# The slot table of a mixture of experts: first 256 rows of each expert summed on chip, later positions scattered to DRAM

### Which function is being tuned?

```python
def hierarchical_moe(xn, w_rg, b_rg, w_re, b_re, w1, w3, w2):
    ...
    top_v, top_i = lax.top_k(e_in_group, MOE_TOPK)
    gate = p_g * jax.nn.softmax(top_v, axis=-1)
    expert = g_idx[:, None].astype(jnp.int32) * EXPERTS_PER_GROUP + top_i.astype(jnp.int32)
    ...
    buf_tok = jnp.zeros((P,), jnp.int32).at[dest_sorted].set(tok_flat[order])
    ...
    def block_ffn(args):
        tok, e = args
        xb = xt[tok]
        hb = jax.nn.silu(xb @ w1[e]) * (xb @ w3[e])
        return hb @ w2[e]
    ...
    y = jnp.einsum('nk,nkd->nd', gate.astype(xt.dtype), y_assign)
```

### What was edited?

A position below 256 is split into its row within a half block (0 to 127) and a column for half and expert (0 to 63). For each group, `route2` builds one-hot arrays of both, and TensorE multiplies them: one half of the product holds the token's place in its chunk, the other the number of its chunk and choice, plus one. VectorE sums the four groups in `sacc`, and `slot_rows` decodes the sum into `slots`; an entry of zero marks a row that nobody uses. Only positions of 256 and more keep a destination within `tab`; all others get one beyond its bound, which the scatter skips. GpSimd gathers the first rows once `slots` is ready; the last group's scatters stand behind the fourth block's weights, and it waits for all scatters ahead of the second block's work, in front of the fetches of the overflow entries. SyncE no longer reads the table.

```diff
@@ -254,6 +254,16 @@
                 tile128 = sb(pb, "tile128", [128, 8])
                 tile256 = sb(pb, "tile256", [128, 8])
                 destf = sb(pb, "destf", [128, 8])
+                iota128 = sb(pb, "iota128", [128, 128])
+                vtab = sb(pb, "vtab", [128, 2, NCH])
+                posm = sb(pb, "posm", [128, 8])
+                ecol = sb(pb, "ecol", [128, 8])
+                ohp = sb(pb, "ohp", [128, 8, 128], BF16)
+                ohe = sb(pb, "ohe", [128, 8, 64], BF16)
+                ohv = sb(pb, "ohv", [128, 8, 2, 64], BF16)
+                sacc = sb(pb, "sacc", [128, 128])
+                sdst = sb(pb, "sdst", [128, 64])
+                sfar = sb(pb, "sfar", [128, 64])
 
             wring = sbn(pbc, "wring", 4, [128, 3, 4096], BF16)
             pc = ExitStack()
@@ -342,6 +352,8 @@
         x1_st = sems("x1_st", 2)
         rows_in = sems("rows_in", 4)
         ob_st = sems("ob_st", 3)
+        oh_rdy, slot_ps, slot_v = z_rdy, zT_ps, yb_mix
+        OH0, SP0, SV0 = 4 * (NS - PS), 4 * (NS - PS), 8 * (NS - PS)
         gath_in = sems("gath_in", 4)
         y_st = sems("y_st", 3)
         xTf_in = sems("xTf_in", 2)
@@ -780,6 +792,8 @@
                         pe.wait_ge(x3T_rdy, 4 * c)
                         if counted:
                             pe.wait_ge(cnt_rdy, 2 * counted)
+                        if c >= 4:
+                            pe.wait_ge(slot_v, SV0 + (c - 2) // 2)
                     for kc in range(8):
                         ins = pe.matmul(banks[half][:], lhsT=aT[:, kc, i * 128:(i + 1) * 128],
                                         rhs=Wxo[:, kc, half * 512:(half + 1) * 512], start=kc == 0, stop=kc == 7)
@@ -820,11 +834,22 @@
                     ins = pe.matmul(banks[1][:, 128:128 + NE], lhsT=onesb[:], rhs=mskb[:, j, :], start=j == 0, stop=j == 3)
                 ins.then_inc(cnt_ps, 1)
 
+            def slot_table(g):
+                pe.wait_ge(oh_rdy, OH0 + g + 1)
+                if g < 3:
+                    pe.wait_ge(x3T_rdy, 4 * min(2 * g + 4, NP))
+                for kc in range(8):
+                    ins = pe.matmul(banks[1][:, 256:384], lhsT=ohp[:, kc, :], rhs=ohv[:, kc, :, :].rearrange("p a b -> p (a b)"),
+                                    start=kc == 0, stop=kc == 7)
+                ins.then_inc(slot_ps, 1)
+
             for r in range(NP + 4):
                 a, b, c = r, r - 1, r - 2
                 counted = (r - 3) // 2 if r >= 5 else 0
                 if r >= 5 and r % 2:
                     counts(counted - 1)
+                if r >= 6 and r % 2 == 0:
+                    slot_table((r - 6) // 2)
                 if a < NP:
                     x_T(a, 0)
                     x_T(a, 1)
@@ -845,6 +870,7 @@
                     router(c)
                 if 0 <= b < NP:
                     attend(b)
+            slot_table(3)
 
 
             def rows_T(n):
@@ -1720,6 +1746,10 @@
             dve.tensor_scalar(out=tokf[:], in0=biota[:, 0:NCH], scalar1=128.0, scalar2=pidx[:, 0:1], op0=ALU.mult,
                               op1=ALU.add).then_inc(picked_v, 1)
             dve.wait_ge(picked_v, 5)
+            dve.tensor_copy(out=iota128[:, 0:64], in_=biota[:])
+            dve.tensor_scalar(out=iota128[:, 64:128], in0=biota[:], scalar1=64.0, scalar2=None, op0=ALU.add)
+            for k in range(2):
+                dve.tensor_scalar(out=vtab[:, k, :], in0=biota[:, 0:NCH], scalar1=16.0 * k + 1.0, scalar2=None, op0=ALU.add)
             for k in range(2):
                 dve.tensor_copy(out=rec[:, :, k, 0:1].rearrange("p a b -> p (a b)"), in_=tokf[:]).then_inc(picked_v, 1)
                 dve.tensor_scalar(out=rec[:, :, k, 1:2].rearrange("p a b -> p (a b)"), in0=tokf[:],
@@ -1853,19 +1883,57 @@
                                          in_=sel[:].rearrange("p v c e -> p (v c) e"), axis=AX.X, op=ALU.add))
                 dve.tensor_copy(out=gate2[:, :, 4 * g:4 * g + 4], in_=picked[:, 4:6, :])
                 pos = picked[:, 0:2, :].rearrange("p k c -> p (k c)")
+                twoe = picked[:, 2:4, :].rearrange("p k c -> p (k c)")
                 rstep_(dve.tensor_tensor(out=over[:], in0=pos.unsqueeze(2).to_broadcast([128, 8, 16]),
                                          in1=thr[:].unsqueeze(1).to_broadcast([128, 8, 16]), op=ALU.is_ge))
                 dve.tensor_reduce(out=tile128[:], in_=over[:], axis=AX.X, op=ALU.add)
-                dve.tensor_reduce(out=tile256[:], in_=over[:].rearrange("p k (a b) -> p k a b", b=2)[:, :, :, 1:2],
-                                  axis=AX.XY, op=ALU.add)
-                rstep_(dve.scalar_tensor_tensor(out=destf[:], in0=pos, scalar=512.0,
-                                                in1=picked[:, 2:4, :].rearrange("p k c -> p (k c)"),
-                                                op0=ALU.mult, op1=ALU.add))
+                rstep_(dve.tensor_reduce(out=tile256[:], in_=over[:].rearrange("p k (a b) -> p k a b", b=2)[:, :, :, 1:2],
+                                         axis=AX.XY, op=ALU.add))
+                if g:
+                    dve.wait_ge(slot_ps, SP0 + g)
+                dve.scalar_tensor_tensor(out=posm[:], in0=tile128[:], scalar=-128.0, in1=pos, op0=ALU.mult, op1=ALU.add)
+                rstep_(dve.tensor_tensor(out=ecol[:], in0=tile128[:], in1=twoe, op=ALU.add))
+                rstep_(dve.scalar_tensor_tensor(out=ecol[:], in0=tile256[:], scalar=128.0, in1=ecol[:], op0=ALU.mult, op1=ALU.add))
+                rstep_(dve.tensor_tensor(out=ohe[:], in0=ecol[:].unsqueeze(2).to_broadcast([128, 8, 64]),
+                                         in1=biota[:].unsqueeze(1).to_broadcast([128, 8, 64]), op=ALU.is_equal))
+                dve.tensor_tensor(out=ohp[:], in0=posm[:].unsqueeze(2).to_broadcast([128, 8, 128]),
+                                  in1=iota128[:].unsqueeze(1).to_broadcast([128, 8, 128]), op=ALU.is_equal)
+                dve.tensor_scalar(out=ohv[:, :, 0, :], in0=ohe[:], scalar1=pidx[:, 0:1], scalar2=None, op0=ALU.mult)
+                for k in range(2):
+                    ins = dve.tensor_tensor(out=ohv[:, 4 * k:4 * k + 4, 1, :], in0=ohe[:, 4 * k:4 * k + 4, :],
+                                            in1=vtab[:, k, 4 * g:4 * g + 4].unsqueeze(2).to_broadcast([128, 4, 64]),
+                                            op=ALU.mult)
+                ins.then_inc(oh_rdy, 1)
+                rstep_(dve.scalar_tensor_tensor(out=destf[:], in0=pos, scalar=512.0, in1=twoe, op0=ALU.mult, op1=ALU.add))
                 rstep_(dve.scalar_tensor_tensor(out=destf[:], in0=tile256[:], scalar=62.0, in1=destf[:], op0=ALU.mult,
                                                 op1=ALU.add))
-                dve.scalar_tensor_tensor(out=desti[:, :, 4 * g:4 * g + 4], in0=tile128[:].rearrange("p (k c) -> p k c", k=2),
-                                         scalar=-65535.0, in1=destf[:].rearrange("p (k c) -> p k c", k=2), op0=ALU.mult,
-                                         op1=ALU.add).then_inc(picked_v, 1)
+                rstep_(dve.scalar_tensor_tensor(out=destf[:], in0=tile128[:], scalar=-65535.0, in1=destf[:], op0=ALU.mult,
+                                                op1=ALU.add))
+                rstep_(dve.tensor_scalar(out=tile128[:], in0=tile256[:], scalar1=0.5, scalar2=float(4 * FAR), op0=ALU.is_lt,
+                                         op1=ALU.mult))
+                dve.tensor_tensor(out=desti[:, :, 4 * g:4 * g + 4], in0=tile128[:].rearrange("p (k c) -> p k c", k=2),
+                                  in1=destf[:].rearrange("p (k c) -> p k c", k=2), op=ALU.add).then_inc(picked_v, 1)
+
+            def add_slots(g):
+                dve.wait_ge(slot_ps, SP0 + g + 1)
+                if g:
+                    dve.wait_ge(slot_v, SV0 + g)
+                    dve.tensor_tensor(out=sacc[:], in0=banks[1][:, 256:384], in1=sacc[:], op=ALU.add).then_inc(slot_v, 1)
+                else:
+                    dve.tensor_copy(out=sacc[:], in_=banks[1][:, 256:384]).then_inc(slot_v, 1)
+
+            def slot_rows():
+                place, chunk = sacc[:, 0:64], sacc[:, 64:128]
+                dve.wait_ge(slot_v, SV0 + 4)
+                dve.scalar_tensor_tensor(out=sdst[:], in0=chunk, scalar=128.0, in1=place, op0=ALU.mult, op1=ALU.add)
+                rstep_(dve.tensor_scalar(out=sfar[:], in0=chunk, scalar1=0.5, scalar2=float(FAR), op0=ALU.is_lt, op1=ALU.mult))
+                rstep_(dve.scalar_tensor_tensor(out=sdst[:], in0=sdst[:], scalar=-128.0, in1=sfar[:], op0=ALU.add, op1=ALU.add))
+                both = slots[:].rearrange("p e t r -> p (e t) r")
+                dve.tensor_copy(out=both[:, :, 1:2].rearrange("p a b -> p (a b)"), in_=sdst[:])
+                rstep_(dve.tensor_scalar(out=sfar[:], in0=sdst[:], scalar1=float(NCH * 128), scalar2=float(-NCH * 128),
+                                         op0=ALU.is_ge, op1=ALU.mult))
```

(24 more changed lines are left out.)

### What does the profiler show before the change?

How to read it: one execution, slowest core, us unless ns; L and a number is a source line. 1 busy time by engine, 2 the same in 40 slices (tenths; PEclk the granted TensorE clock), 3 DMA queues, 4 the chain that set the end, 5 groups by cost and what they waited for, 6 DMA issues and landing times.

```text
span 2563.8 us, 42923 instructions; the slowest of 8 cores (2531.9 to 2563.8 us)
## 1 busy us (share of the span) xinstructions
PE 1945.7 (76%) x12696; PEld 1161.9 (45%) x12696; DVE 1245.9 (49%) x2532; ACT 1133.8 (44%) x2043; POOL 785.3 (31%) x964
## 2 busy tenths in 40 slices
PE   1789999899778878878862688742878888888760
PEld 0345554444333333334431576531655655556540
DVE  0566676677577478478570556560111111111128
ACT  1676767676545545445531655411322222222223
POOL 3434444441311512411310000152444533443410
PEclk9899999999998999999996888865989998999985
DMA  8698667743323523514317421085989898889959
GB/s 183 166 181 156 140 147 159 181 149 132 132 83 120 185 83 116 178 70 136 128 66 167 142 74 58 18 136 72 171 150 166 177 168 172 162 182 175 182 149 333
DMA packets 129602, 368.34 MB, mean 144 GB/s; under 512 B 34647, under 2 KB 53463, under 8 KB 107488
## 3 DMA queue, kind: packets, MB, share of 16 engines
q0 software_dynamic: 67824, 157.46, 35.0%
q1 hardware_dynamic: 47728, 166.18, 19.8%
q10 hardware_dynamic: 13824, 41.95, 5.0%
HBM read 568.88 MB, written 90.73 MB: 257 GB/s over the span
## 4 chain that ended last, share of the span: by engine, by line
PE 39%; DMA 23%; DVE 17%; issue 11%; ACT 6%; POOL 1%; SPq 1%; DVEq 1%; ACTq 1%; another core or an unknown queue 0%; POOLq 0%
DMA obuf<-s_ob,s_slots 12%; PE bank L516 9%; PE bank L496 6%; PE bank L871 6%; DVE s_cacc L1497 5%; PE bank L884 5%; PE bank L784 2%; DMA s_xTs<-xT_seq 2%; DMA s_xt<-xseq 2%; PE bank L732 2%; DMA tab<-s_rec,s_desti 2%; DMA s_wring<-obuf 2%; DVE s_Cm L1515 2%; PE bank L595 2%; PE bank L807 1%
## 5 line engine op out<-in xcount | busy, mean ns | idle before, releaser
L1497 DVE SCALAR_TENSOR_TENSOR s_cacc<-s_pre,s_convw,s_cacc 128x512 f32<-128x512 f32 x480 | 375.6, 783 | 37.0 <-DVE s_cacc L1497 2.3
L516 PE MATMUL bank<-s_wsb,s_xTb 128*128 128x512 bf16 x1536 | 365.8, 388 | 11.1 <-DVE s_tt L1530 6.9
L871 PE MATMUL bank<-s_xbT,s_wring 128*128 128x256 bf16 x3008 | 338.6, 274 | 1.4 <-ACT s_xbT L1310 1.4
L871 PEld LDWEIGHTS bank<-s_xbT,s_wring 128*128 128x128 bf16 x3008 | 295.6, 98 | 46.8 <-issue 1.7
L1955 DVE COPY s_ob<-bank 128x512 f32<-128x512 f32 x94 | 65.0, 691 | 445.6 <-DMA obuf<-s_ob,s_slots 269.9
L2019 POOL TENSOR_SCALAR s_xTb<-s_xTs,s_gmix 128x512 bf16<-128x512 f32 x128 | 209.2, 1638 | 177.4 <-DMA s_xTs<-xT_seq 172.2
L884 PE MATMUL bank<-s_wring,s_hgT 128*128 128x512 bf16 x752 | 208.2, 424 | 66.5 <-DVE s_hgT L1946 63.2
L516 PEld LDWEIGHTS bank<-s_wsb,s_xTb 128*128 128x128 bf16 x1536 | 146.4, 99 | 176.4 <-issue 27.1
L1327 ACT COPY s_ob<-bank 128x512 f32<-128x512 f32 x94 | 55.4, 590 | 380.0 <-DMA obuf<-s_ob,s_slots 298.8
L516 PE MATMUL bank<-s_Wv,s_xTb 128*128 128x512 bf16 x768 | 186.1, 386 | 14.6 <-DVE s_pre L1487 10.1
L496 PE MATMUL bank<-s_xTb,s_Wk 128*128 128x512 bf16 x768 | 195.0, 400 | 1.3 <-ACT s_mnT L1106 1.3
(11 more groups left out here) (276 smaller groups left out, 3289.2 us busy)
## 6 DMA issues: line engine op xcount, KB each, us to landing
s_wsb<-wst SPq DMA_DIRECT2D x74, 1024.0 KB, 5.0
s_xt<-xseq ACTq DMA_DIRECT2D x64, 512.0 KB, 4.8
s_xTs<-xT_seq SPq DMA_DIRECT2D x128, 256.0 KB, 3.9
s_wring<-w1r POOLq DMA_DIRECT2D x32, 1024.0 KB, 12.7
s_wring<-w3r POOLq DMA_DIRECT2D x32, 1024.0 KB, 17.6
s_wring<-w2r POOLq DMA_DIRECT2D x32, 1024.0 KB, 24.2
wst<-w_in POOLq DMA_DIRECT2D x16, 1024.0 KB, 12.9
s_wring<-obuf SPq DMA_DIRECT2D x16, 1024.0 KB, 12.1
```

What stands on the lines that cost most here:

```text
L516: ins = pe.matmul(bk[:], lhsT=xin(s)[:, kc, c * 128:(c + 1) * 128], rhs=w[:, kc, off:off + 512], start=kc == 0, stop=kc == 7)
L871: ins = pe.matmul(banks[2 * q + m][:, i * CAP:(i + 1) * CAP], lhsT=w[:, kc, fc * 128:(fc + 1) * 128], rhs=xbT[n % 2][:, kc, :], start=kc = ...
L1497: dve.scalar_tensor_tensor(out=cacc[n % 4][:], in0=pre[n % 4][:, j:j + 512], scalar=convw[:, ci, j:j + 1], in1=cacc[n % 4][:], op0=ALU.mul ...
```

### How fast was the old version?

| | before |
|---|---|
| median of 3 runs | 2570.34 us (2569.2 to 2571.97) |
| the profiled execution, its own time | 2564.81 us |
| its span, slowest core | 2563.8 us |
| spans of the eight cores | 2531.9 to 2563.8 us |
| mean granted TensorE clock, slowest core | 0.895 |
| busy: PE, DVE, ACT, POOL | 1945.7, 1245.9, 1133.8, 785.3 us |
| chain that ended last, by engine | PE 39%, DMA 23%, DVE 17%, issue 11%, ACT 6% |
| its largest DMA piece | `obuf<-s_ob,s_slots` 12% |
| software DMA queue | 157.46 MB, 35.0% of 16 engines' span |

### Did it help?

Run time went down by 1.4%.

The kernel became faster. In 20 runs of each, the changed kernel has a median of 2546.86 us, and the ratio of its times to those of the kernel before is 0.9862, with a 95% interval of 0.9836 to 0.9887. On the 2570.34 us of before that is a gain of 35 us (29 to 42). This ratio is not that of 2546.86 to 2570.34 us: it leaves out executions in which the cores of one die ran at a lower clock and took longer. Also, the 2570.34 us are the median of the first three executions of the kernel before, and most of its 20 took longer (median of all 20: 2589.85 us).

What follows compares the result with a forecast made beforehand. The prediction took the kernel there to be bound by a pass through DRAM, with the expert stage paced by transfers. 34 us removed against 12 us of delay gave 22 us gained: 2548 us, range 2530 to 2564 us.

Steps and rivals of the forecast that it cites:

- the main term: Between token mixing and expert stage: wait for last scatters, table read and idle queue removed, about 34 us.
- The wait for the last scatters is removed: Before the first gather of rows: the 45.71 us from the last scatter's issue until the table can be read go away.
- The stage ends earlier by as much as its transfers resume earlier, from an idle queue: Expert stage, taken as paced by transfers at DMA share 0.88: removed idle from about 1745 to 1779 us, about 34 us.
- The price of the on-chip work: Routing on VectorE: about 5 us per group, partly hidden in the first two, some 3 us at the end; 12 us delay.
- The strongest way to the other side: Before the second block's stores: GpSimd waits 45 us again for the last eight scatters, giving 2580 us; chance of slower 0.08.

### Why was the forecast right, and what it had wrong?

The forecast was 2548 us, faster by 22 us; the measured time is 2546.86 us, and by the ratio (0.9862, 0.9836 to 0.9887) the gain is 35 us. The direction and the range held, but the main term was sized too small, the price of the added work too, and the cause of the main term was named wrongly. That 2548 us lies so near the measured median is in part luck: in the traces of the two kernels the removed time is 7 us larger than forecast and the added work at least 4 us dearer.

**The main cause of the gain is that the 8-byte records of the first 256 positions are no longer written to DRAM.** The four kernels with the on-chip table, with records dropped or written and with or without the wait for all scatters ahead of the first gathers, show it (ratios to the kernel before, and the time from the last destinations to the first transposes, mean of eight cores):

| | records dropped | all records written |
|---|---|---|
| first gathers wait for all scatters | 0.9920 (0.9886 to 0.9954), 20.9 us | 1.0034 (0.9992 to 1.0076), 46.7 us |
| they don't wait | 0.9862 (0.9836 to 0.9887), 15.0 us | 1.0006 (0.9974 to 1.0038), 38.5 us |

Dropping the records is worth 0.0114 where the gathers wait (1.0034 - 0.9920, 29 us of 2570) and 0.0144 where they don't (37 us). The four ratios come from different rounds, each with the kernel before in them, so these differences carry both intervals, some 15 to 43 us and 26 to 48 us. The new order without the dropping gives 0.0028 (7 us), within the intervals, and nothing at all against the kernel before (1.0006). With the dropping it gives 0.0058 (15 us), only just beyond the intervals, and in the profiled executions nothing: the first transposes come 5.9 us sooner, the expert stage is 4.7 us longer, and the mean of the eight spans is 2523.6 against 2523.8 us.

**"The wait for the last scatters is removed": the time was there, the reason was not.** The forecast read the 45.71 us between the last scatter and the read of the table as a wait that ends once nobody waits. But a kernel that does not wait, with every record written, had its gather land 36.68 us after issue instead, behind the scatters in the same queue. Of two kernels that still wait for all scatters, with the same on-chip work, the one that writes all records waits 34.16 us and the one that drops them 9.10 us, each in its slowest core. Most of the time was thus the writing. A part was backlog of weights: with the third block's weights behind the scatters in the kernel before, they were through in 27.24 us, and the time came back in the read of the table. The row that should have told it was in the trace of before. Read in stretches of 10 us, the slowest core shows a DMA share of 0.67 from 1740 to 1750 us and then nothing, for 20 us, with the scatters still not reported as landed:

```profile
1740.00:1750.00 10.00, 0.00 (x0) 0.00 (x0) 0.00 (x0) 0.00 (x0) 0.00 (x0) 0.50 0.67 36
1750.00:1760.00 10.00, 0.00 (x0) 0.00 (x0) 0.00 (x0) 0.00 (x0) 0.00 (x0) 0.50 0.00 0
1760.00:1770.00 10.00, 0.00 (x0) 0.00 (x0) 0.00 (x0) 0.00 (x0) 0.00 (x0) 0.50 0.00 0
```

The forecast took this as one average of 0.22 over 30 us and called it an idle queue. An idle queue would have released the waiter. What fits is a queue with writes outstanding that the profile no longer counts; the kernel with the on-chip work and all records written has such a stretch as well, over 20 us at a share of 0.00 in its slowest core. The Trainium skill (DMA: Bandwidth & Descriptors, section Specifications) says that a DMA engine does a read-modify-write for transfers below 512 B. The dearness of 8-byte writes agrees with that in direction; whether this is the mechanism no run here shows, and the profile does not show the memory's side. The same page of the Trainium skill (section Anatomy of one DMA) puts the fixed cost of a DMA at about 2 us, most of it the receipt of the last write. It adds that this can be surprisingly long when the write goes to HBM. Here the scatters were reported 20 us after the last counted packet, so the figure does not hold for a run of small writes, and the warning does.

**"The stage ends earlier by as much as its transfers resume earlier, from an idle queue": its end did move with its start, but the idle queue was not there.** The forecast priced the gain by 34 us of idle queue, from about 1745 us to the fourth block's weights at 1779 us. With these weights issued ahead of the wait in the kernel before, the DMA engines moved 16 and then 3 GB/s while the scatters drained, the first transposes came 20.4 us later (76.7 against 56.3 us after the last destinations), and the kernel took 1.0067 times as long (1.0027 to 1.0108). In the changed kernel the expert stage starts 25.1 us earlier on the mean of the cores and ends 26.2 us earlier; from first to last transposes it took 686.7 us before and 685.6 us after. That its transfers set this length is not shown: with the fourth block's weights on their way before it began, it took 690.5 us, no less. That compute sets it is not shown either, and it is not fixed: over the kernels measured here it went from 680.9 to 699.8 us.

**The price of the on-chip work was higher than forecast.** 12 us were forecast in all. Each group was put at 5 us, and its large passes came out about as priced: they measured 0.69, 1.23, 0.35 and 0.75 us. But the forecast let part of the work hide in the first two groups, and that did not show. From the first to the last destinations the stretch grew from 127.9 to 136.9 us, 9.0 us for three groups, and the first destinations came 7.3 us later, 16 us together. (In the other kernels with this work they came 3.9 to 6.6 us later, and in one without it 5.0 us, so some of the 7.3 us is chance.) The slots were written 1.9 us after the last destinations in the slowest core (1738.4 to 1740.3 us). With the on-chip work added and all records written and waited for as in the kernel before, the kernel took 1.0034 times as long (0.9992 to 1.0076), 9 us; in that, the wait for the scatters had shrunk, which took part of the price back.

**The mis-sized term** is thus the removed wait: 34 us were counted, the means over the cores show 41.3 us (56.3 to 15.0, in which the decoding of the new table is already paid). With 16.3 us of routing set against it, and the 1.1 us by which the expert stage is shorter, that makes 26 us, as the 25.4 us by which the mean span fell. The ratio's 29 to 42 us is more than this pair of executions shows. The profiled execution of the kernel before, 2564.81 us, is shorter than all 20 of its times in the comparison (lowest 2566.41 us), so the pair understates the gain; where the rest lies, no trace here shows.

**The strongest way to the other side, the last eight scatters behind the fourth block's weights, is real where the records are written.** With all of them written GpSimd waited 11.49 us for these scatters before the second block's work, and the expert stage took 697.9 us. With the records dropped there was no such wait, and it took 685.6 us. The same dropping that made the gain took the danger away, and the forecast treated the two as independent.

What is left open: how many records the changed kernel still writes was not counted, fewer but larger writes of the same table were not tried, and what the small writes wait for in the memory is not in the profile.

### What carries over to other kernels?

A stretch in which a waiter sits, TensorE is still and the DMA share is 0.00 is not an idle queue if what was issued is a scatter of small records to DRAM: count the writes, and expect whatever is put behind them in the same queue to wait as well. To shorten it, write fewer records; moving the wait, the read or a block of weights around it gave nothing clear of the noise, or a loss, as long as the records were written. And to price such a change, run it as a square of two, each part with and without the other: here, all with the on-chip work, neither gave 1.0034, the reordering alone 1.0006, the dropping with the old order 0.9920, and both 0.9862.

### What did the runs show of the hardware that was not expected?

- A scatter whose descriptors lie beyond the bound still counts as many packets (67824 in the software queue of both kernels), but is through much faster: the wait behind the last of 32 scatters was 9.10 us with the records of first positions dropped and 34.16 us with all written, in kernels alike in all else.
- 8-byte writes to DRAM hold up later transfers of the same queue: with weights behind them the core's DMA engines moved 16 and 3 GB/s in two stretches of 10 us, where they otherwise move some 170 GB/s. In the first of these the DMA share is 1.80: a packet's time counts although it moves little.
- Neighbouring places (128 records of 8 bytes side by side) cost the kernel about as much as places 4 KB apart: 1.0019 against 1.0006, with overlapping intervals.
- A stretch of 20 us with a DMA share of 0.00 and 0 GB/s can lie between the last counted packet of small writes and the report that they have landed (1750 to 1769 us in the kernel before).
